# Norm statistics of a two-block model: squares and tiles added on GpSimd and VectorE ahead of the matrix products

### What is the reference?

```python
o = rms_norm(o, head_g)            # GLA: mean of squares over 256 features, per token

def conformer_branch(a, g, z, conv_w, conv_b, ln_w, ln_b):
    u = a * jax.nn.sigmoid(g)
    u = causal_depthwise_conv(u, conv_w, conv_b)
    u = jax.nn.silu(layernorm(u, ln_w, ln_b))     # mean and variance over 512 features
    return u * jax.nn.silu(z)
```

### What was edited?

In GLA, GpSimd adds the two 128x512 tiles of squares, and TensorE takes four one-column sums instead of eight. In the conformer norm the four tiles are added first (one addition on GpSimd, two on VectorE), and the mean is one product; the four squares go to four buffers, GpSimd adds them with three additions in a row, and the variance is one product with ONES, 128x512, which leaves it on every partition. The root and the reciprocal are then taken on 128x512, and the spread and the four transposes are gone. The variance's steps on VectorE and ScalarE move from slot at0+90 to at0+91, where the products with it already were.

```diff
 def gla_pe(e, h):
-            e.wait_ge(*a_.at("square1", t))
+            e.wait_ge(*gl_s[n].at("squares", t))
             for b in range(TB):
-                for a in range(2):
-                    mm = e.matmul(mid[0][:, b:b + 1], gl_sq[:, a, b * P:(b + 1) * P], ONES[:, 0:1], start=a == 0, stop=a == 1)
+                mm = e.matmul(mid[0][:, b:b + 1], gl_sq[:, 0, b * P:(b + 1) * P], ONES[:, 0:1], start=True, stop=True)
+        def gla_pool(e, h):
...
+            e.wait_ge(*gl_a[n].at("square1", t))
+            e.tensor_tensor(gl_sq[:, 0, :], gl_sq[:, 0, :], gl_sq[:, 1, :], ALU.add).then_inc(*gl_s[n].mark("squares"))
...
         def cfm_norm_pe(e, l):
             yield
-            for k in range(4):
-                mm = e.matmul(mid[0][:, :], ONES[:, :], cf_v[:, k, :], start=k == 0, stop=k == 3)
-            mm.then_inc(*cf_p.mark("mean"))
-            yield
-            for k in range(4):
-                e.wait_ge(*cf_a.at(f"sq{k}", l))
-                for b in range(TB):
-                    mm = e.matmul(mid[1][:, k * TB + b:k * TB + b + 1], cf_sq[:, k % 2, b * P:(b + 1) * P], ONES[:, 0:1],
-                                  start=True, stop=True)
-                mm.then_inc(*cf_pv.mark("sum"))
-            yield
-            e.wait_ge(*cf_d.at("spread", l))
-            for b in range(TB):
-                mm = e.transpose(mid[1][:, b * P:(b + 1) * P], cf_m[:, b * P:(b + 1) * P], IDENT[:, :])
-            mm.then_inc(*cf_p.mark("cast"))
+            e.wait_ge(*cf_d.at("total", l))
+            e.matmul(mid[0][:, :], ONES[:, :], cf_q[:, 0, :], start=True, stop=True).then_inc(*cf_p.mark("mean"))
+            yield
+            yield
+            e.wait_ge(*cf_g.at("squares", l))
+            e.matmul(mid[1][:, :], ONES[:, :], cf_q[:, 0, :], start=True, stop=True).then_inc(*cf_pv.mark("sum"))
...
+        def cfm_norm_pool(e, l):
...
+            e.tensor_tensor(cf_q[:, 0, :], cf_v[:, 0, :], cf_v[:, 1, :], ALU.add).then_inc(*cf_g.mark("half"))
+            yield
+            total = cf_q[:, 0, :]
+            for k in range(1, 4):
                 e.wait_ge(*cf_a.at(f"sq{k}", l))
+                ins = e.tensor_tensor(total, total, cf_q[:, k, :], ALU.add)
+                if k < 3:
+                    e.drain()
+            ins.then_inc(*cf_g.mark("squares"))
...
         def cfm_norm_dve(e, l):
+            e.tensor_tensor(cf_q[:, 1, :], cf_v[:, 2, :], cf_v[:, 3, :], add)
+            e.wait_ge(*cf_g.at("half", l))
+            e.drain()
+            e.tensor_tensor(cf_q[:, 0, :], cf_q[:, 0, :], cf_q[:, 1, :], add).then_inc(*cf_d.mark("total"))
...
-            e.wait_ge(*cf_pv.at("sum", l * 4 + 3))
-            e.tensor_reduce(cf_st, mid[1][:, 0:4 * TB].rearrange("p (k b) -> p b k", b=TB), AX, add)
-            e.drain()
-            e.tensor_scalar(cf_st, cf_st, 1.0 / 512, EPS, m, add).then_inc(*cf_d.mark("var"))
+            yield
+            e.wait_ge(*cf_pv.at("sum", l))
+            e.tensor_scalar(cf_m, mid[1][:, :], 1.0 / 512, EPS, m, add).then_inc(*cf_d.mark("var"))
             e.wait_ge(*cf_a.at("root", l))
-            e.reciprocal(cf_st, cf_st)
-            e.drain()
-            e.tensor_copy(cf_m.rearrange("p (b n) -> p b n", b=TB),
-                          cf_st.rearrange("p (b o) -> p b o", o=1).broadcast_to([P, TB, P])).then_inc(*cf_d.mark("spread"))
-            yield
-            e.wait_ge(*cf_p.at("cast", l))
+            e.reciprocal(cf_m, cf_m)
+            e.drain()
             for k in range(4):
-                e.tensor_tensor(cf_v[:, k, :], cf_v[:, k, :], mid[1][:, :], m).then_inc(*cf_d.mark(f"t{k}"))
+                e.tensor_tensor(cf_v[:, k, :], cf_v[:, k, :], cf_m, m).then_inc(*cf_d.mark(f"t{k}"))
```

More of the change, by code:

```diff
@@ L1027, in build @@
                                     "mean spread mix0 mix1") for n in range(2)]
+        gl_s = [steps(f"gl_pool{n}", "squares") for n in range(2)]
         A = Arena(MID_AB, MID_AB + GLA_N)
@@ L1147, in gla_pe @@
             yield
+        def gla_pool(e, h):
+            n, t = h % 2, h // 2
+            for _ in range(15):
+                yield
+            e.wait_ge(*gl_a[n].at("square1", t))
+            e.tensor_tensor(gl_sq[:, 0, :], gl_sq[:, 0, :], gl_sq[:, 1, :], ALU.add).then_inc(*gl_s[n].mark("squares"))
+            for _ in range(GLA_STEPS - 15):
+                yield
         def gla_act(e, h):
@@ L2051, in build @@
         cf_cd = steps("cf_conv_dve", "pad") , steps("cf_taps_dve", "v")
-        cf_p, cf_a = steps("cf_pe", "mean cast"), steps("cf_act", "sq0 sq1 sq2 sq3 root u0 u1 u2 u3")
-        cf_d = steps("cf_dve", "c0 c1 c2 c3 var spread t0 t1 t2 t3 y0 y1 y2 y3")
+        cf_p, cf_a = steps("cf_pe", "mean"), steps("cf_act", "sq0 sq1 sq2 sq3 root u0 u1 u2 u3")
+        cf_d = steps("cf_dve", "total c0 c1 c2 c3 var t0 t1 t2 t3 y0 y1 y2 y3")
+        cf_g = steps("cf_pool", "half squares")
         CD = [dram(f"cfm_conv{l}", [4, P, L]) for l in range(2)]
@@ L2129, in cfm_norm_pe @@
             yield
-            e.wait_ge(cf_vin, 32 * (l + 1))
             for x in CFM_AFTER[l]:
                 e.wait_ge(*x)
-            for k in range(4):
-                mm = e.matmul(mid[0][:, :], ONES[:, :], cf_v[:, k, :], start=k == 0, stop=k == 3)
-            mm.then_inc(*cf_p.mark("mean"))
+            e.wait_ge(*cf_d.at("total", l))
+            e.matmul(mid[0][:, :], ONES[:, :], cf_q[:, 0, :], start=True, stop=True).then_inc(*cf_p.mark("mean"))
             yield
-            for k in range(4):
-                e.wait_ge(*cf_a.at(f"sq{k}", l))
-                for b in range(TB):
-                    mm = e.matmul(mid[1][:, k * TB + b:k * TB + b + 1], cf_sq[:, k % 2, b * P:(b + 1) * P], ONES[:, 0:1],
-                                  start=True, stop=True)
-                mm.then_inc(*cf_pv.mark("sum"))
             yield
-            e.wait_ge(*cf_d.at("spread", l))
-            for b in range(TB):
-                mm = e.transpose(mid[1][:, b * P:(b + 1) * P], cf_m[:, b * P:(b + 1) * P], IDENT[:, :])
-            mm.then_inc(*cf_p.mark("cast"))
+            e.wait_ge(*cf_g.at("squares", l))
+            e.matmul(mid[1][:, :], ONES[:, :], cf_q[:, 0, :], start=True, stop=True).then_inc(*cf_pv.mark("sum"))
             yield
@@ L2153, in build @@
         cf_pv = steps("cf_var_pe", "sum")
+        def cfm_norm_pool(e, l):
+            yield
+            e.wait_ge(cf_vin, 32 * (l + 1))
+            for x in CFM_AFTER[l]:
+                e.wait_ge(*x)
+            e.wait_ge(*at_ld.at("tables", l))
+            e.tensor_tensor(cf_q[:, 0, :], cf_v[:, 0, :], cf_v[:, 1, :], ALU.add).then_inc(*cf_g.mark("half"))
+            yield
+            total = cf_q[:, 0, :]
+            for k in range(1, 4):
+                e.wait_ge(*cf_a.at(f"sq{k}", l))
+                ins = e.tensor_tensor(total, total, cf_q[:, k, :], ALU.add)
+                if k < 3:
+                    e.drain()
+            ins.then_inc(*cf_g.mark("squares"))
+            yield
+            yield
+            yield
+            yield
+            yield
         def cfm_norm_act(e, l):
@@ L2159, in cfm_norm_act @@
                 e.wait_ge(*cf_d.at(f"c{k}", l))
-                if k >= 2:
-                    e.wait_ge(*cf_pv.at("sum", l * 4 + k - 2))
-                e.activation(cf_sq[:, k % 2, :], cf_v[:, k, :], ACT.Square).then_inc(*cf_a.mark(f"sq{k}"))
+                e.activation(cf_q[:, k, :], cf_v[:, k, :], ACT.Square).then_inc(*cf_a.mark(f"sq{k}"))
+            yield
             yield
             e.wait_ge(*cf_d.at("var", l))
-            e.activation(cf_st, cf_st, ACT.Sqrt).then_inc(*cf_a.mark("root"))
-            yield
+            e.activation(cf_m, cf_m, ACT.Sqrt).then_inc(*cf_a.mark("root"))
             for k in range(4):
@@ L2183, in cfm_norm_dve @@
             yield
-            e.wait_ge(*cf_pv.at("sum", l * 4 + 3))
-            e.tensor_reduce(cf_st, mid[1][:, 0:4 * TB].rearrange("p (k b) -> p b k", b=TB), AX, add)
-            e.drain()
-            e.tensor_scalar(cf_st, cf_st, 1.0 / 512, EPS, m, add).then_inc(*cf_d.mark("var"))
-            e.wait_ge(*cf_a.at("root", l))
-            e.reciprocal(cf_st, cf_st)
-            e.drain()
-            e.tensor_copy(cf_m.rearrange("p (b n) -> p b n", b=TB),
-                          cf_st.rearrange("p (b o) -> p b o", o=1).broadcast_to([P, TB, P])).then_inc(*cf_d.mark("spread"))
-            yield
-            e.wait_ge(*cf_p.at("cast", l))
+            yield
+            e.wait_ge(*cf_pv.at("sum", l))
+            e.tensor_scalar(cf_m, mid[1][:, :], 1.0 / 512, EPS, m, add).then_inc(*cf_d.mark("var"))
+            e.wait_ge(*cf_a.at("root", l))
+            e.reciprocal(cf_m, cf_m)
+            e.drain()
             for k in range(4):
-                e.tensor_tensor(cf_v[:, k, :], cf_v[:, k, :], mid[1][:, :], m).then_inc(*cf_d.mark(f"t{k}"))
+                e.tensor_tensor(cf_v[:, k, :], cf_v[:, k, :], cf_m, m).then_inc(*cf_d.mark(f"t{k}"))
             yield
@@ L2217, in build @@
         at_w = A(TB, L)
```

(7 more changed lines are left out.)

### What does the profiler show before the change?

How to read it: one execution, slowest core, us unless ns; L and a number is a source line. 1 busy time by engine, 2 the same in 40 slices (tenths; PEclk the granted TensorE clock), 3 DMA queues, 4 the chain that set the end, 5 groups by cost and what they waited for, 6 DMA issues and landing times.

```text
span 3272.6 us, 43047 instructions
## 1 busy us (share of the span) xinstructions
PE 3250.9 (99%) x15826; PEld 2643.6 (81%) x15826; DVE 2089.6 (64%) x3172; ACT 1268.8 (39%) x1987; POOL 141.8 (4%) x116
## 2 busy tenths in 40 slices
PE   8999999999999999999999999999999999999999
PEld 7888888787888888888878887787778888778777
DVE  5665656687776566534264776677757477676863
ACT  4333324445443345523132224524534222642641
POOL 3000000001020000000020000000002000000000
PEclk9999999999999999999999999999999999999999
DMA  5333436677776676746453454545547354555445
GB/s 178 123 124 109 136 125 196 213 247 264 253 277 203 196 223 191 249 174 212 148 179 106 148 171 148 187 146 177 186 170 255 109 171 132 188 166 180 172 163 203
DMA packets 302097, 588.83 MB, mean 180 GB/s; under 512 B 64280, under 2 KB 111128, under 8 KB 301888
## 3 DMA queue, kind: packets, MB, share of 16 engines
q1 hardware_dynamic: 301888, 586.09, 53.7%
HBM read 453.77 MB, written 132.20 MB: 179 GB/s over the span
## 4 chain that ended last, share of the span: by engine, by line
PE 93%; DVE 3%; ACT 1%; DVEq 1%; DMA 1%; issue 1%; SPq 0%; ACTq 0%
PE bank L561 70%; PE bank L560 13%; PE bank L2007 1%; PE bank L1102 1%; PE bank L738 1%; PE bank L1132 1%; PE bank L1422 1%; PE bank L1453 1%; PE bank L1608 0%; PE bank L1597 0%; PE bank L2328 0%; DVEq L2638 0%; PE bank L1007 0%; PE bank L1610 0%; PE bank L2358 0%
## 5 line engine op out<-in xcount | busy, mean ns | idle before, releaser
L561 PE MATMUL bank<-act_high,weights_high 128*128 128x512 f32 x3584 | 1424.7, 398 | 14.7 <-DVE act_low L544 11.3
L561 PE MATMUL bank<-act_low,weights_high 128*128 128x512 f32 x3584 | 1401.6, 391 | 0.0
L473 DVE TENSOR_TENSOR weights_low<-weights_raw,weights_high 128x1024 fp32r<-128x1024 f32 x528 | 654.4, 1240 | 724.5 <-ACT weights_high L404 711.2
L404 ACT ACTIVATE weights_high<-weights_raw 128x1024 fp32r<-128x1024 f32 x528 | 557.5, 1057 | 1416.3 <-PE bank L561 1206.8
L561 PE MATMUL bank<-act_high,weights_low 128*128 128x512 f32 x3584 | 963.0, 389 | 0.0
L561 PEld LDWEIGHTS bank<-act_high,weights_high 128*128 128x128 f32 x3584 | 676.1, 189 | 163.8 <-DVE act_low L544 11.3
L561 PEld LDWEIGHTS bank<-act_low,weights_high 128*128 128x128 f32 x3584 | 676.2, 189 | 136.2 <-issue 1.2
L561 PEld LDWEIGHTS bank<-act_high,weights_low 128*128 128x128 f32 x3584 | 672.7, 188 | 140.1
L560 PE MATMUL bank<-weights_high,act_high 128*128 128x512 f32 x640 | 253.1, 396 | 0.0
L560 PE MATMUL bank<-weights_high,act_low 128*128 128x512 f32 x640 | 249.4, 390 | 0.0
L2105 DVE SCALAR_TENSOR_TENSOR residual_in<-residual_in,arena 128x512 f32<-128x512 f32 x240 | 181.2, 755 | 20.3 <-issue 1.5
(11 more groups left out here) (323 smaller groups left out, 2484.2 us busy)
## 6 DMA issues: line engine op xcount, KB each, us to landing
weights_raw<-in_w_all SPq DMA_DIRECT2D x528, 512.0 KB, 3.5
convert_in<-mix SPq DMA_DIRECT2D x80, 256.0 KB, 4.4
fm_b<-stream_out SPq DMA_DIRECT2D x72, 256.0 KB, 3.3
mix<-arena SPq DMA_DIRECT2D x64, 256.0 KB, 3.1
x_part<-stream_out SPq DMA_DIRECT2D x48, 256.0 KB, 4.4
residual_in<-x_part SPq DMA_DIRECT2D x48, 256.0 KB, 5.4
x<-stream_out SPq DMA_DIRECT2D x48, 256.0 KB, 5.2
convert_in<-x SPq DMA_DIRECT2D x48, 256.0 KB, 4.0
```

The source lines that it names most:

```text
L404: e.activation(WH[:, t % 3, :], RAW[:, t % 3, :], ACT.Copy).then_inc(wh_ready, 1)
L473: e.tensor_tensor(WL[:, t % 3, :], RAW[:, t % 3, :], WH[:, t % 3, :].bitcast(F32), ALU.subtract).then_inc(wl_ready, 1)
L561: return e.matmul(bank[s][:, :], a[:, s * P:(s + 1) * P], h, start=start, stop=stop)
```

### What were the times without the change?

| what | value |
|---|---|
| time, median of 3 (range) | 3272.28 us (3271.72 to 3272.84) |
| profiled execution, time and span | 3274.4 us, span 3272.6 us |
| TensorE / VectorE / ScalarE / GpSimd busy | 99% / 64% / 39% / 4% |
| granted TensorE clock over the span | 0.998 |
| all waits of TensorE for other engines in the GLA stretch, 100 to 560 us | 0.4 us |
| GLA head 1: both squares done on ScalarE, sum starts on TensorE | 213.78 us, 218.83 us |
| four transposes L2146 of a layer, two of attention behind them | 2253.55 us to 2253.99 us |
| layer 0, VectorE: L2185 to L2191 (variance, root, reciprocal of 128x4, spread) | 2250.35 us to 2251.73 us |
| layer 0, VectorE: four products L2196 with the spread root | 2257.58 us to 2260.06 us, 679 ns each |
| 128x512 ScalarE square from SBUF (L2162) | 0.63 us |

### Did it help?

Change in run time: +0.2%.

The changed kernel takes 3278.92 us (median of 15 runs, 3276.85 to 3280.03), the kernel before 3271.72 us (15 runs beside it, 3270.23 to 3273.98). The ratio is 1.002, 95% interval 1.0013 to 1.0028: about 7 us slower.

A forecast was written before the change was run, and what follows sets the result against it. TensorE was taken to bound GLA, and VectorE's chain the stretch beside the conformer norm. 2 x 3.1 - 3.4 = +2.8 us, with some clock possibly lost, gave 3276 us; range 3265 to 3284 us.

The forecast's parts named there:

- The direction and the bound: Conformer norm: TensorE's 7.5 us saved per layer lies ahead of a wait for VectorE, so only VectorE's chain counts.
- The other outcome that the prediction allowed: Conformer norm: VectorE finds slack, TensorE's 7.5 us per layer stay saved, 3254 us; faster by over 0.2%: chance 0.17.
- The reciprocal: Conformer norm, VectorE: a reciprocal of 128x512, at 6.3 ns per element, adds 3.4 us per layer.
- The root: Conformer norm, right before the four products: the root adds 0.7 us per layer to VectorE's chain.
- the variance read from the product: Conformer norm, VectorE: reading the variance from 128x512 adds 0.69 us per layer.
- its three terms: Conformer norm, VectorE's chain: variance read 0.69 us, root 0.7 us and reciprocal 3.4 us, entered as +4.9 us per layer.
- GpSimd's three additions: Conformer norm: GpSimd's additions, about 4.8 us, may hold TensorE 1 to 2 us, inside its idle gap.
- waits for ScalarE: Conformer norm, VectorE's chain: some 0.4 us of waits for ScalarE go, part of the 1.8 us lost per layer.
- 3.1 were forecast: Conformer norm: VectorE's chain gains 4.9 us and loses 1.8 us, about +3.1 us per layer.
- In GLA 3.4 us were forecast: GLA, bound by TensorE: eight fewer records per head save 0.85 us, 3.4 us for four heads.
- no change within 0.2%: Whole kernel: 3276 us, a time within 0.2% of before; chance 0.55, against 0.28 for slower by over 0.2%.
- The half clock: Conformer norm, TensorE: the half clock behind the one-column sums, costing about 1.6 us per layer, goes.

The follow-up runs named there:

- the old variance put back: The changed kernel with the earlier kernel's variance restored, GLA's part and the new mean kept: 3268.95 us against 3271.48 us, ratio 0.9993.

### Why the kernel became slower, and what the prediction had right and wrong

**The main cause.** Beside the conformer norm VectorE sets the time, not TensorE, and the new variance put about 6 us per layer of longer work on VectorE's chain, which runs from the centring to attention's last weights: a reciprocal of 128x512 that takes 3.35 us where one of 128x4 took 0.18 us, and three multiplications of attention's rotation (the turning of its queries and keys) that take 4.05 us instead of 1.26 us because GpSimd adds squares at the same moment. The kernel before took 3271.3 to 3271.7 us and the changed one 3278.92 us. With the reciprocal cut to 4 of 512 elements a row, the others left as they are, it took 3273.26 us; with the additions replaced by products on TensorE 3272.76 us; with both 3267.68 us, and the chain was back at 39.9 us (39.7 us before in the first layer, 45.6 us changed). Those two are the loss.

**The direction and the bound: right.** The prediction said that TensorE's savings beside the norm, some 7.5 us per layer, would buy nothing, because a wait for VectorE at the last attention weights stands behind them. TensorE's work there fell by 7.1 and 6.7 us in the two layers, if the 1.7 us that it loses to half clock later are set aside, and in each layer it now stops for 7.3 us ahead of attention's logits: these need attention's keys, which ScalarE copies behind its SiLU, which waits for VectorE's products, which wait for the reciprocal. From those products to the last weights VectorE's chain is as long as before (23.4 us in both). The other outcome that the prediction allowed, slack on VectorE and 3254 us, is out. What had told this in advance was a wait of only 0.40 us in the profile before. In this stretch it meant that TensorE arrived just ahead of VectorE, so that what TensorE saves ahead of it is lost and what VectorE gains in length is paid.

**The reciprocal: right.** It was worked out from a 128x16 and a 128x128 reciprocal, 6.3 ns per element, as 3.4 us; it took 3.35 us. The root was put at 0.7 us and its wait took 0.70 us, the variance read from the product at 0.69 us and took 0.69 us. From the weights' split ahead of the four products to those products the chain grew by 4.8 us (6.79 us against 1.97 us), forecast 4.9 (its three terms add up to 4.8).

**What was missed: GpSimd is not free beside VectorE.** The prediction asked only whether GpSimd's three additions would be ready in time for TensorE, and put them at 1 to 2 us inside its idle time; TensorE did not wait for them at all. It did not ask what VectorE was doing meanwhile. VectorE was multiplying pairs of tiles in SBUF, and the three multiplications took 2.8 us more. In the first layer 2.5 us of that are left where the next step, a reduction, begins. With no additions on GpSimd each multiplication was at 0.42 us again. The Trainium skill states this, in the page "SBUF — State Buffer", section "Who interferes with whom": a VectorE instruction with two SBUF inputs contends with a GpSimd instruction that reads SBUF, the shared ports are an exclusive lock, and VectorE with at most one SBUF input, outside its 2-port modes, does not contend. The trace agrees: the two slowest multiplications each began when an addition (1.29 us) had just begun and ended 0.28 us after its end, 1.1 us later than alone. The centring, which reads one of its two tiles from PSUM, kept its 2.48 us for four, though an addition ran beside the last 0.45 us of it.

The kernel before had it in its own trace. There the split of weights, L473, which reads two tiles in SBUF, takes 1.225 us in the median of 528, but up to 2.32 us beside GpSimd's additions for the projection norms (the line's summary, then timelines of VectorE and GpSimd):

```profile
L473 DVE TENSOR_TENSOR weights_low<-weights_raw,weights_high x528: 1209/1225/2322, 7.4 to 3254.3; 128x1024 fp32r<-128x1024 f32 x176
...
2494.55 2.32 DVE L473 TENSOR_TENSOR weights_low<-weights_raw,weights_high 128x1024 fp32r<-128x1024 f32 x1
...
2494.29 1.50 POOL L462 TENSOR_TENSOR square_sum<-square_sum,squares 128x512 f32<-128x512 f32 x1 [0.21 <-ACT squares L452]
2495.94 2.07 POOL L462 TENSOR_TENSOR square_sum<-square_sum,squares 128x512 f32<-128x512 f32 x1 [0.16 <-issue]
```

**Smaller terms.** The forecast took 0.4 us per layer off the chain for waits for ScalarE. In the first layer such a wait of 0.22 us went and the rest did not. In the second the wait was longer in the kernel before and all of it went (VectorE's timeline, kernel before):

```profile
3026.92 1.22 DVE L2467 TENSOR_REDUCE arena<-arena 128x16 f32<-128x1024 f32 x1 [1.49 <-ACT arena L2385]
```

ScalarE was late there because its third square waited 1.87 us until TensorE's one-column sums had freed a buffer; the changed kernel has four buffers. So the chain grew by 5.9 us in the first layer and by 4.6 us in the second (41.0 to 45.6 us). In the first the centring began 1.25 us earlier after the stretch's start (6.29 us against 7.54 us), and so both stretches grew by 4.6 to 4.7 us, where 3.1 were forecast. In GLA 3.4 us were forecast. Each head's sums are 0.9 us shorter, but behind the first head VectorE is then 0.9 us late, which fits a multiplication that took longer beside GpSimd's addition, so about 2.5 us are left in the trace. GLA's part alone measured 3269.23 us against 3271.48 us, ratio 0.9994 with an interval that includes 1.

**The sum.** Forecast were 2 x 3.1 - 3.4 = +2.8 us, and 3276 us with some lost clock. Measured parts are 2 x 4.65 - 2.5 = +6.8 us, and the medians say +7.2 us, 2.6 times the forecast sum. The sign and VectorE's chain as the bound held; the term for that chain was a third too small, for want of the contention. It would have been further off, had the contention (2.8 us per layer) not been offset in part by things that were not forecast either: the earlier centring in one layer, the vanished wait in the other. The time is inside the forecast range of 3265 to 3284 us, and 7.2 us is 0.22%, just past the "no change within 0.2%" that was held most likely.

**The half clock.** In the kernel before, TensorE runs at 0.51 of full speed for 3.4 us behind 3.7 us of one-column sums, and the prediction counted that as part of what TensorE saves. It did go. In the changed kernel another such stretch comes with the 7.26 us stop: the granted clock is 0.56 from 2258.20 to 2261.90 us, while TensorE does nothing, and twelve records of the logits then take 3.72 us instead of 2.00 us, at 0.51. The Trainium skill, "TensorE: Matmul & The Clock Gate", part 1 on the clock gate, has an idle TensorE fall to 1.2 GHz, and the trace agrees. Neither stretch shows in the total of these two traces, since VectorE's chain goes on beside them. It is not always so: in the trace with the GLA part alone the clock was 0.52 from 2239.2 to 2246.0 us, over the end of the one-column sums and behind them, and VectorE then waited 0.85 us for a ScalarE conversion that had waited for TensorE.

### What carries over to other kernels?

Before moving work off the busiest engine, look for the first wait behind that place, however short: if another engine arrives there at the same time, its chain is the price, and here the saving on the busy engine was worth nothing. Taking a value for each token after it has been spread over 128x512 costs the full width in every step that follows; a reciprocal there cost 3.35 us against 0.18 us on four columns plus a 0.43 us spread. Work given to GpSimd is to be checked against what VectorE does at that moment: additions that take 1.3 us each held up multiplications of two SBUF tiles by up to 1.1 us each. A trace may show it before anything is changed: compare the longest and the median time of one VectorE line (here 2.32 and 1.225 us) and look what GpSimd does beside the longest.

### What did the runs show of the hardware that was not expected?

- Three GpSimd additions of 128x512 (1.29 us each) made three VectorE multiplications of 128x256 take 1.03, 1.51 and 1.51 us instead of 0.42 us, in both layers and again with the short reciprocal.
- The same additions took 1.29 us each, three in a row 4.17 us. The forecast of about 4.8 us rested on a mean of 1.59 us for the projection norms' additions (L462), which run from 1.27 to 2.35 us in the kernel before.
- A single addition on GpSimd did the same to other VectorE work on SBUF tiles: six multiplications of 128x128 took 3.18 us instead of 2.41 us (the GLA part alone, first head), and a weight split of 128x1024 took 2.18 us instead of 1.22 us (the old variance put back, first layer). VectorE instructions beside such additions that read their one tile from PSUM kept their 0.75 us.
- TensorE was busy without a gap and its clock still halved: 32 records of one-column sums over 3.7 us, and then 0.51 for 3.4 us, in the kernel before (0.50 for 3.4 us in the second layer). With one product of 512 columns in their place this did not occur.
